# Sixteen more tokens scored by gathered rows of the first table, while the second table stays dense for them

### What does this kernel compute?

```python
def peer_ffn(xn, wq, sub_keys, u_tab, v_tab):
    ...
    best_s, best_p = lax.top_k(cand_s, PEER_TOPK)
    idx = jnp.take_along_axis(cand_i, best_p, axis=-1)
    gate = jax.nn.softmax(best_s, axis=-1)
    ...
        act = jnp.einsum('td,thkd->thk', xb.astype(jnp.float32), u_tab[ib].astype(jnp.float32))
        wgt = jax.nn.gelu(act) * gb
        return jnp.einsum('thk,thkd->td', wgt, v_tab[ib].astype(jnp.float32))
```

### What does the change do?

The dense tokens of the first table are cut to 144 (`TS`), those of the second stay at 160 (`TD`). The 16 tokens between become a seventh row group for the first table alone, the first one to be gathered: 112 gathers instead of 96. Its 128 x 16 activations go through gelu, are spread by VectorE (`mixed_rows`), turned by one small matmul (`mixed_weights`) and multiplied onto the gates (`mixed_gates`), which ScalarE then multiplies onto the one-hot matrices of these tokens. The last four gate tiles so are the weights themselves: ScalarE copies all of their 128 columns, and VectorE's product on them is left out. VectorE's row dots go from 2 to 2.5 with each pair.

```diff
@@ -63,7 +63,11 @@
 TD = T - ROW_TOKENS
 GTOK = P // PH
 RGROUPS = ROW_TOKENS // GTOK
+MIXED = GTOK
+TS = TD - MIXED
+SGROUPS = RGROUPS + 1
 ROWS = RGROUPS * TOPK
...
@@ -71,12 +75,14 @@
...
 GBATCHES = TD // BATCH
-ARENA = 46196
+FIRST_MIXED = TS // BATCH
...
 POOL_ROWS, SUM_LAG = 12, 9
-DOTS_BEFORE, DOTS_NUM = 18, 4
+DOTS_BEFORE, DOTS_NUM = 18, 5
+SPREAD_MIXED, SET_MIXED = 24, 25
...
@@ -378,7 +385,8 @@
         condition = nc.dram_tensor("condition", (P, KC), F32).ap()
         ring_dots = {}
         IDX_AFTER = 5
-        SPREAD_AFTER = [0, 1, 27, 34, 42, 50]
+        SPREAD_AFTER = [0, 1, 27, 31, 37, 44, 50]
+        IX_SPLIT = [(0, 4), (4, SGROUPS)]
...
@@ -1008,7 +1016,7 @@
                         for x in range(2):
                             c = (2 * a + x) * P
                             for k in range(KC):
-                                last = mm(ps[:, x * TD:(x + 1) * TD], w[:, k, c:c + P], HT[:, k, 0:TD],
+                                last = mm(ps[:, x * TS:(x + 1) * TS], w[:, k, c:c + P], HT[:, k, 0:TS],
...
@@ -1017,6 +1025,8 @@
                             row_indices()
                         if 2 * q + a == SELECT_AFTER:
                             selections()
+                        if 2 * q + a == SPREAD_MIXED:
+                            mixed_weights()
...
                         transposes(f"sel{b}", [x[:, own] for x in (BI, BJ, GATE)], banks=UPPER)
+
+                def mixed_weights():
+
+                    pe.wait_ge(s("mixed_acts"), since("mixed_acts") + 1)
+                    ps = begin("mixed", UPPER)
+                    end(mm(ps[:, 0:MIXED], MIXROW, SELG, True, True), "mixed")
...
@@ -1438,18 +1454,20 @@
 
                 def expert_activations(m):
 
-                    ps = bank(f"u{m}")[:, 0:2 * TD].rearrange("p (i t) -> p i t", i=2)
-                    done = gated_before(m) * BATCH
+                    ps = bank(f"u{m}")[:, 0:2 * TS].rearrange("p (i t) -> p i t", i=2)
+                    done = min(gated_before(m) * BATCH, TS)
                     jobs.wait_full(act, f"u{m}")
                     if done:
                         last = act.activation(ps[:, :, 0:done], ps[:, :, 0:done], ACT.Gelu_apprx_tanh)
-                    if done < TD:
-                        last = act.activation(WA[:, 2 * m:2 * m + 2, done:TD], ps[:, :, done:TD],
+                    if done < TS:
+                        last = act.activation(WA[:, 2 * m:2 * m + 2, done:TS], ps[:, :, done:TS],
                                               ACT.Gelu_apprx_tanh)
...
                 def gate_onehots(n):
 
+                    if n == FIRST_MIXED:
+                        act.wait_ge(s("mixed_set"), since("mixed_set") + 1)
...
@@ -1460,7 +1478,7 @@
                 def gates_out(n):
 
                     jobs.wait_full(act, f"g{n}")
-                    i = 2 * pairs_before(n)
+                    i = 2 * pairs_before(n) if n < FIRST_MIXED else 0
                     act.activation(
                         WA[:, i:XTILES, n * BATCH:(n + 1) * BATCH].rearrange("p i t -> p t i"),
...
@@ -1507,13 +1525,14 @@
                         gate_onehots(0)
                         gate_onehots(1)
                         act.wait_ge(s("gate_moved"), layer * 32 + 16)
+                        row_activations(0)
                     for n in range(gated_before(m), gated_before(m + 1)):
                         gates_out(n)
                         if n + 2 < GBATCHES:
                             gate_onehots(n + 2)
-                for g in range(RGROUPS):
+                for g in range(1, SGROUPS):
                     row_activations(g)
-                act.wait_ge(s("row_acts"), since("row_acts") + RGROUPS)
...
@@ -2258,6 +2277,9 @@
                 def gate_first(n):
 
                     dve.wait_ge(s("g_stored"), since("g_stored") + n + 1)
+                    if n >= FIRST_MIXED:
+                        dve.sem_inc(free(f"g{n}"), 1)
+                        return
                     m = pairs_before(n)
                     if gated_before(m - 1):
                         dve.wait_ge(s("acts_in"), since("acts_in") + m - 1 - FIRST_GATED)
@@ -2271,19 +2293,19 @@
 
                 def gate_second(m):
 
-                    done = gated_before(m) * BATCH
+                    done = min(gated_before(m) * BATCH, TS)
                     dve.wait_ge(s("acts_in"), since("acts_in") + m - FIRST_GATED)
                     dve.wait_ge(s("g_stored"), since("g_stored") + gated_before(m))
-                    ps = reading(f"u{m}")[:, 0:2 * TD].rearrange("p (i t) -> p i t", i=2)
+                    ps = reading(f"u{m}")[:, 0:2 * TS].rearrange("p (i t) -> p i t", i=2)
                     w = WA[:, 2 * m:2 * m + 2, 0:done]
                     dve.tensor_tensor(w, ps[:, :, 0:done], w, ALU.mult).then_inc(free(f"u{m}"), 1)
...
                     dve.tensor_copy(EG.bitcast(U32), ACTV).then_inc(s("idx_picked"), 1)
+
+                def mixed_rows():
+
+                    dve.wait_ge(s("row_acts"), since("row_acts") + 1)
+                    dve.tensor_tensor(MIXROW.rearrange("p (h k) -> p h k", h=PH),
+                                      bc(ACTV[:, 0:TOPK].unsqueeze(1), P, PH, TOPK),
+                                      bc(OWN.unsqueeze(2), P, PH, TOPK), ALU.mult).then_inc(s("mixed_acts"), 1)
+
+                def mixed_gates():
+
+                    ps = reading("mixed")
+                    own = SELT[:, 2, TS:TD]
+                    dve.tensor_tensor(own, ps[:, 0:MIXED], own, ALU.mult).then_inc(free("mixed"), 1)
+                    jobs.wait_read(dve, "mixed")
+                    dve.sem_inc(s("mixed_set"), 1)
...
                 onehots(1)
                 dots = DOTS_BEFORE
                 for m in range(FIRST_GATED, PAIRS_U):
+                    if m == SPREAD_MIXED:
+                        mixed_rows()
+                    if m == SET_MIXED:
+                        mixed_gates()
                     if gated_before(m):
                         gate_second(m)
                     for n in range(gated_before(m), gated_before(m + 1)):
@@ -2345,10 +2385,10 @@
                             for last in range(GBATCHES - 4, GBATCHES):
                                 jobs.wait_read(dve, f"g{last}")
                             dve.sem_inc(s("w_first"), 1)
-                    upto = min(ROWS, DOTS_BEFORE + (m + 1 - FIRST_GATED) * DOTS_NUM // 2)
+                    upto = min(SROWS, DOTS_BEFORE + (m + 1 - FIRST_GATED) * DOTS_NUM // 2)
                     row_dots(dots, upto - dots)
                     dots = upto
-                row_dots(dots, ROWS - dots)
+                row_dots(dots, SROWS - dots)
...
@@ -2362,9 +2402,9 @@
 
                 dve.wait_ge(s("gate_moved"), layer * 32 + 32)
                 for g in range(RGROUPS):
-                    own = slice(g * TOPK, (g + 1) * TOPK)
-                    dve.wait_ge(s("row_acts"), since("row_acts") + g + 1)
-                    steps(dve.tensor_tensor(ACTV[:, own], ACTV[:, own], GG[:, own], ALU.mult))
+                    own = ACTV[:, (g + 1) * TOPK:(g + 2) * TOPK]
+                    dve.wait_ge(s("row_acts"), since("row_acts") + g + 2)
+                    steps(dve.tensor_tensor(own, own, GG[:, g * TOPK:(g + 1) * TOPK], ALU.mult))
                     row_sums(g * TOPK, TOPK)
                     if g:
                         row_heads(g - 1, 0)
...
@@ -2419,14 +2459,14 @@
 
                     rows = ins[table].rearrange("l e d -> (l e) d")
                     for m in range(first, first + count):
-                        n = m % ROWS
+                        n = m if m < SROWS else m - SROWS + TOPK
                         j = m % RING
                         if RING <= m < RING + POOL_ROWS:
                             pool.wait_ge(s("row_summed"), since("row_summed") + m - RING + 1)
                         elif m >= RING:
                             pool.wait_ge(s("rows_used"), since("rows_used") + m - RING - POOL_ROWS + 1)
-                        if m >= ROWS + VALUE_LEAD:
-                            pool.wait_ge(s("v_used"), since("v_used") + (m - ROWS - VALUE_LEAD) // (ROWS // XQ) + 1)
+                        if m >= SROWS + VALUE_LEAD:
+                            pool.wait_ge(s("v_used"), since("v_used") + (m - SROWS - VALUE_LEAD) // (ROWS // XQ) + 1)
                         pool.indirect_dma_start(
                             out=GR[j], out_offset=None, in_=rows, in_offset=bass.IndirectOffsetOnAxis(
                                 ap=EG[:, n:n + 1].bitcast(U32), axis=0)).then_inc(gathered[j], 16)
...
                 pool.sem_inc(tick, 1)
@@ -2471,8 +2511,8 @@
                 move_out(GATE, "gate_moved")
                 gathers("peer_u_2", at, 6)
                 move_in(GG, "gate_moved")
-                gathers("peer_u_2", at + 6, ROWS - at - 6)
-                gathers("peer_v_2", ROWS, ROWS)
```

More of the change, by code:

```diff
@@ L65 @@
 RGROUPS = ROW_TOKENS // GTOK
+MIXED = GTOK
+TS = TD - MIXED
+SGROUPS = RGROUPS + 1
 ROWS = RGROUPS * TOPK
```

(54 more changed lines are left out.)

### What does the profiler show before the change?

The page is one execution under the profiler, slowest core; times in us unless marked ns, Lnnn a source line. Parts: engine busy times, 40 slices in busy tenths (PEclk is TensorE's granted clock), DMA queues, the critical chain, the costliest instruction groups (busy, mean ns, idle before and its releaser), DMA issues.

```text
span 2136.3 us, 32111 instructions
## 1 busy us (share of the span) xinstructions
PE 2107.2 (99%) x13206; PEld 1902.6 (89%) x13206; DVE 1263.2 (59%) x2556; ACT 483.8 (23%) x1112; POOL 546.9 (26%) x434
## 2 busy tenths in 40 slices
PE   9998999999999999999999999999999999999999
PEld 6476888886688999999999998578999999999998
DVE  3866312116536897889544445654798889644444
ACT  4115300002421234443000002341224444100000
POOL 0000000000000275454333341000065454433332
PEclk9999999999999999999999999999999999999999
DMA  9640334344333699999999996324499999999996
GB/s 389 274 151 36 138 118 177 128 162 163 138 138 119 252 382 393 389 387 392 409 409 409 405 409 261 133 99 158 158 371 384 383 385 408 398 409 409 408 409 272
DMA packets 113259, 609.46 MB, mean 285 GB/s; under 512 B 10201, under 2 KB 11737, under 8 KB 94682
## 3 DMA queue, kind: packets, MB, share of 16 engines
q1 hardware_dynamic: 57402, 403.78, 48.8%
q0 software_dynamic: 55424, 201.55, 23.9%
q10 hardware_dynamic: 288, 2.10, 0.3%
HBM read 606.23 MB, written 1.15 MB: 284 GB/s over the span
## 4 chain that ended last, share of the span: by engine, by line
PE 92%; DMA 5%; DVE 1%; ACT 1%; issue 0%; SPq 0%; ACTq 0%; DVEq 0%
PE psum L444 90%; DMA arena<-in_peer_v 4%; PE psum L504 2%; DMA arena<-in_w_mod 1%; DVE arena L1778 0%; DMA XT<-in_x 0%; DVE arena L1790 0%; PE psum L564 0%; ACT arena L1118 0%; DVE rstd L2357 0%; ACT HT L1282 0%; ACT arena L1152 0%; DVE rstd L1646 0%; DVE arena L2100 0%; ACT arena L1402 0%
## 5 line engine op out<-in xcount | busy, mean ns | idle before, releaser
L444 PE MATMUL psum<-arena 128*128 128x160 f32 (+5 forms) x6386 | 975.2, 314 | 10.3 <-DMA arena<-in_peer_v 4.1
L444 PEld LDWEIGHTS psum<-arena 128*128 128x128 f32 (+1 forms) x6386 | 900.6, 190 | 67.0 <-issue 27.6
L444 PE MATMUL psum<-HT,arena 128*128 128x160 f32 (+1 forms) x5472 | 871.6, 319 | 4.0 <-ACT HT L1282 3.5
L444 PEld LDWEIGHTS psum<-HT,arena 128*128 128x128 f32 x5472 | 819.7, 190 | 41.5 <-issue 6.0
L2293 DVE SCALAR_TENSOR_TENSOR arena<-arena,small 128x1024 f32<-128x1024 f32 x180 | 231.4, 1285 | 295.0 <-DMA arena<-in_peer_v,small 294.6
L2430 POOL DMA_INDIRECT arena<-in_peer_u,small x192 | 246.5, 1284 | 267.3 <-DVE small L2244 171.6
L2430 POOL DMA_INDIRECT arena<-in_peer_v,small x192 | 216.2, 1126 | 360.5 <-PE psum L444 257.6
L2441 POOL TENSOR_TENSOR arena<-arena 128x512 f32<-128x512 f32 x12 | 15.4, 1286 | 726.1 <-ACT arena L1314 725.8
L2244 DVE CUSTOM_DVE_ANT_0 arena<-arena 128x1024 f32<-128x1024 f32 x168 | 198.7, 1222 | 0.8 <-DVE arena L2268 0.6
L444 PE MATMUL psum<-arena,HT 128*128 128x384 f32 (+3 forms) x544 | 194.8, 515 | 0.5 <-DVE HT L1914 0.5
L444 PEld LDWEIGHTS psum<-arena,HT 128*128 128x128 f32 x544 | 103.6, 193 | 82.2 <-issue 34.1
(11 more groups left out here) (256 smaller groups left out, 1108.8 us busy)
## 6 DMA issues: line engine op xcount, KB each, us to landing
arena<-in_peer_ut SPq DMA_DIRECT2D x64, 2048.0 KB, 10.1
arena<-in_peer_v SPq DMA_DIRECT2D x64, 2048.0 KB, 17.2
arena<-in_w_in SPq DMA_DIRECT2D x16, 1536.0 KB, 6.2
arena<-in_w_up SPq DMA_DIRECT2D x11, 2048.0 KB, 8.1
arena<-in_peer_wq SPq DMA_DIRECT2D x8, 2048.0 KB, 7.2
arena<-in_w_mod SPq DMA_DIRECT2D x6, 2048.0 KB, 13.8
arena<-in_w_out SPq DMA_DIRECT2D x6, 2048.0 KB, 7.3
arena<-in_w_down SPq DMA_DIRECT2D x11, 1024.0 KB, 4.8
```

The costliest lines, as they stand in the source:

```text
L444: return pe.matmul(o, a, b, start=start, stop=stop, skip_group_check=True)
```

### How fast was the old version?

| | |
|---|---|
| median of 3 | 2137.89 us (2137.57 to 2143.42) |
| profiled execution | 2136.3 us span |
| TensorE busy | 2107.2 us (99%) |
| VectorE busy | 1263.2 us (59%) |
| ScalarE busy | 483.8 us (23%) |
| GpSimd busy | 546.9 us (26%) |
| DMA | 609.46 MB, mean 285 GB/s |

### Faster or slower?

New time over old: 1.0092, so slower.

The changed kernel takes 2161.24 us (median of 4, 2155.79 to 2162.52) against 2137.73 us before on the same chip: ratio 1.0092, 95% interval 1.0074 to 1.0111, so about 20 us slower. The profiled execution spans 2158.3 us, 22.0 us more than the 2136.3 of before. TensorE's busy time falls from 2107.2 to 2077.3 us; 626.27 MB move instead of 609.46.

What follows compares the result with a forecast made beforehand. The prediction took TensorE and the DMA queues to bound the kernel at once. The score stretch would grow 8 us a layer (6 to 22, less some 2), 16 us for two layers, giving 2153 us, range 2132 to 2174.

Steps and rivals of the forecast that it cites:

- the weight of the added rows: Score stretch: 16 more gathers a layer bring 8.4 MB; 124.8 MB need 306 us at 408 GB/s, 322 at 388.
- TensorE's gain can't be taken: Score stretch: TensorE alone would want 278 of 300 us, but weights it asks for sooner come through the same queues.
- 24 us a layer for the narrower matmuls: First table: sixteen columns fewer save 12 ns a record, 24 us over 2048 records; the new group takes back 2.
- Two us won before the gathers begin: Score stretch, ahead of the gathers: TensorE wins some 2 us a layer, taken off the stretch's growth.
- The score stretch grows by 6 to 22 us, less 2, and 8 as the likeliest: Score stretch, each layer: added bytes lengthen it by 6 to 22 us, less some 2; 8 likeliest, 16 for two layers.
- The sum: Score stretch: 116.4 MB moved in 300 us become 124.8 MB, needing 306 us at 408 GB/s or 322 at 388.
- The forecast's own rival: Score stretch: 388 GB/s was only TensorE's pace; rows fit holes, half of 22 us a layer kept: 2116 us; faster 0.19.
- The value stretch keeps its time: Value stretch behind the score stretch: it keeps its columns and bytes, and so its time.
- VectorE has no room to hide a wait: Score stretch: VectorE's work becomes 277 us, so it has no room to hide a wait either.
- the 16 forecast: VectorE's work, score stretch: 16 more row dots add 21 us, four gate products fewer save 4.5: 261 becomes 277 us.

### Why was the prediction right, and where it missed?

The forecast was slower, 2153 us in a range of 2132 to 2174; measured were 2161.24 us. The direction held, and so did the weight of the added rows. Three of its steps missed, and a fourth was right for a reason that the trace doesn't bear out. The misses partly cancel: the two score stretches grew by 10.6 us where 16 were taken, the two value stretches by 11.4 where nothing was. That the sum came so near is in part luck.

**The main cause.** The change trades matmul columns for gathered rows in a stretch whose DMA share already stood at 0.99. The 16 added gathers bring 8.4 MB a layer. With 7.3 MB a layer of gathered rows taken out again (16 gathers cut short) the ratio to the old kernel fell from 1.0092 to 1.0022; with 23.9 MB out (52 gathers cut short, so fewer bytes than the old kernel moves) it beat the old one, 2121.20 us against 2140.17. With the dots of 16 gathers shortened instead, and all bytes moved, the ratio was 1.0096. So the bytes of the gathered rows are the cause, and not VectorE's added work, which shows once the bytes are gone (2121.20 to 2112.62 us with the dots of the 52 short too). From 812 to 1005 us a gather of the first table landed 13.9 us after its issue (median), against 9.5 before. A gather's buffer, one of eight, is taken again only behind its dot, so late rows also delay the next gathers; no run had more buffers, so what the queues' rate and what the eight buffers have in this isn't separated.

**TensorE's gain can't be taken: right, but not for the reason given.** The forecast argued that TensorE asks sooner for weight tiles that come through the same queues. These weren't late: neither before nor after did TensorE wait for a tile of the first table, and from 812 to 1005 us these landed in 10.4 us (median) in both kernels. TensorE waited 14.3 us behind the first gate tile of the first layer for ScalarE's copies and one-hots, which stand behind VectorE's work, and VectorE waited for gathered rows (800 to 1050 us, in the first layer; us in all, times, longest):

```profile
DVE arena L2263 <- DMA arena<-in_peer_u,small: 19.3, 16, 3.1
```

From 850 to 1000 us TensorE, busy for all 150 us before, stood idle for 13 us. Widening the matmuls again to 160 columns gave 2163.87 us against 2161.24, with overlapping intervals. The forecast set 24 us a layer for the narrower matmuls; they came out at 27, since a record of 160 columns takes 135.9 ns and not 133.6. It had divided the time of 1024 records in a row by their number, but gate tiles of 128 columns are among them.

**Two us won before the gathers begin: won, and lost again.** In the first layer the first gather was issued 30.6 us after the start of the first pair of tiles, instead of 32.7. But at the first gate tile nothing is left of that, nor of the 25 x 32 x 13.1 ns = 10.5 us that TensorE's 25 pairs need less: 112.4 us passed from the first pair to the first gate tile before and 112.5 after. The transposes of what VectorE's search for the best 16 and its softmax give began 99.2 us after the first pair instead of 103.1, TensorE having waited 5.5 us for VectorE. Behind that it ran at half clock (see below), then waited 1.6 us for the new spread activations, and the 3.9 us were gone. With the matmuls wide again it was 114.2 us, so the narrower ones did no more there than pay for the new step. These are its waits in the first layer, from 700 to 1050 us of the changed kernel; before there were none (us in all, times, longest):

```profile
PE psum L512 <- ACT arena L1492: 7.5, 2, 4.1
PE psum L452 <- ACT arena L1475: 6.8, 6, 1.8
PE psum L512 <- DVE arena L2364: 5.5, 1, 5.5
PE psum L452 <- DVE arena L2338: 1.6, 1, 1.6
```

The first two rows are behind the first gate tile: L1492 copies the next group's tokens, and must wait until VectorE has used up an earlier group's gathered rows; L1475 makes the one-hots, behind VectorE's dots in VectorE's order.

**The score stretch grows by 6 to 22 us, less 2, and 8 as the likeliest: too much.** It grew by 4.8 and 5.8 us. The sum took 408 GB/s as the most that the queues give; from 850 to 1000 us they gave 416, against 391 in the same stretch before, and so took up part of the added bytes. The forecast's own rival, that the old rate was only what TensorE's pace asked for, was right about the rate; but TensorE's gain was not kept for that.

**The value stretch keeps its time: wrong.** It has the same columns and bytes, and yet went from 287.3 to 293.9 us in the first layer and from 287.5 to 292.3 in the second, half of the whole loss. TensorE waited there for tiles of the second table (first layer, before and after; us in all, times, longest):

```profile
PE psum L444 <- DMA arena<-in_peer_v: 2.1, 2, 1.8
PE psum L452 <- DMA arena<-in_peer_v: 7.6, 10, 1.3
```

Both TensorE (busy for 285.1 of the 287.3 us before) and the DMA (408 GB/s from 1850 to 2100 us) are near their pace there, so it counts how much is loaded ahead when the stretch starts. From its first to its last matmul the queues moved 399 GB/s x 293.9 us = 117.3 MB in the first layer, against 402 x 287.3 = 115.5 MB before: 1.8 MB more was left to move in it. One reason is that the dots of the first table, which free the ring's buffers, end late. Before, the first gather of the second table was issued at 1005.01 us, 15.1 us ahead of its first matmul at 1020.09; after, at 1013.29, 11.6 us ahead of 1024.91. The eighth gather, the last of the lead, came 0.2 us behind the start before and 4.0 us after:

```profile
1013.29 1.40 POOL L2470 DMA_INDIRECT arena<-in_peer_v,small  x1 [0.30 <-issue]
...
1028.94 0.94 POOL L2470 DMA_INDIRECT arena<-in_peer_v,small  x1 [1.77 <-DVE small L2263]
```

With 52 gathers of the first table cut short the eighth was issued at 1009.23 us, 1.1 us ahead of the second table's start at 1010.32, and the value stretch was 288.8 us long with its own bytes untouched; TensorE waited 1.9 us for its tiles. But the gathers aren't all of it: with the dots of these 52 short too the eighth came 2.7 us ahead of the start, and the stretch took 289.6 us, more than before. There the first weight tile of the second table was issued 18.2 us ahead of its first matmul, against 19.9 before and 19.9 with the matmuls wide again: narrower matmuls also leave a load less time ahead. No run moved a lead alone, so these two reasons are argued from the traces and not isolated.

**VectorE has no room to hide a wait: right, in second place.** Its work grew by 12 us a layer (1263.2 to 1287.3 us in all), not by the 16 forecast, and its waits for gathered rows reached TensorE through the one-hots. With 52 gathers cut short, cutting their dots as well gave 2112.62 instead of 2121.20 us; with all bytes moved, shorter dots gave nothing.

### What carries over to other kernels?

Where TensorE is busy all the time and the DMA share stands at 0.99 beside it, moving work from matmul columns to gathered rows can lengthen the stretch. Price the added bytes, but not at the old rate, and ask which engine waits for them: here it was not TensorE for its weights but VectorE for its rows, and TensorE behind it. A saving ahead of a fixed meeting point with another engine (here VectorE's search) is worth nothing past that engine's time. And a stretch in which loads set the pace seems to inherit the lead of the one before it, so that a late ring costs twice; this was argued from the traces.

### What did the runs show of the hardware?

Granted clock of TensorE around its 5.5 us wait, changed kernel (us, PE busy, clock, DMA share, GB/s):

```profile
786.00:792.00 6.00, 6.00 (x51) 1.00 0.97 401
792.00:798.00 6.00, 0.57 (x5) 0.92 0.99 421
798.00:800.00 2.00, 1.89 (x9) 0.50 1.00 404
800.00:805.00 5.00, 5.00 (x27) 0.62 0.61 175
805.00:810.00 5.00, 4.60 (x38) 1.00 0.97 330
```

TensorE came out of the wait at half clock, 1.2 instead of 2.4 GHz. Six transposes took 1.54 us instead of 0.82, and 64 records 10.15 us where 64 x 122.8 ns are 7.9: some 3 us on top of the wait. Behind a wait of 4.07 us at 884 us the clock stood at 0.50 again, and eight transposes took 1.97 us instead of 1.04. The Trainium skill, "TensorE: Matmul & The Clock Gate", section "What's actually happening", says that the throttled state is the default and that activity releases it; the trace agrees, with 0.50 right behind the wait.

The other surprise is the rate: loads from HBM ran at 416 GB/s over 150 us with gathers and weight tiles mixed, more than the 408 of the value stretch. The DMA share didn't tell that this much was left: it stood at 0.99 with 391 GB/s before and at 1.02 with 416 after, and at 1.00 with 352 when 52 gathers and their dots were cut short. The Trainium skill, "DMA: Bandwidth & Descriptors", section "Where 436 GB/s comes from", has the fabric's ceiling at 435 GB/s and says that for transfers between HBM and SBUF the HBM side binds, at about 358, which it works out as one core's half of a stack's 716. The trace, of a kernel on one core, stays under the first figure and is well above the second; here the measurement decides.
